# Gather tiles laid out by token, routing in four steps, last-stage loads moved

### What is the reference?

```python
def block(xb):                                     # xb: normalised rows h2, 1024 wide
    q = (xb @ w_q).reshape(-1, 8, 2, 128)          # 8 heads, two half keys
    s = einsum('nhpk,hpek->nhpe', q, sub_keys)     # 128 scores per head and half
    s1, i1 = top_k(s[:, :, 0], 16); s2, i2 = top_k(s[:, :, 1], 16)
    cand = s1[..., :, None] + s2[..., None, :]     # 256 candidates per head
    top_s, pos = top_k(cand, 16)                   # 16 of 16384 experts per head
    g = softmax(top_s)
    act = gelu(einsum('nd,nhkd->nhk', xb, u[idx])) * g
    return einsum('nhk,nhkd->nd', act, v[idx])
x = x + g2 * block(h2)
y = rmsnorm(x, final_norm_g)
```

### What was edited?

- A tile is now laid out by token: partitions 0 to 85 hold one row for each of the 86 tokens, and the 42 partitions left over (`EXTRA`) serve further rows, of tokens 0 to 41 in the first 21 tiles of a half (`phase` 0), of tokens 42 to 83 in the next 21 (phase 1) and of the last two tokens in the 43rd (phase 2). So the rows of h2 that belong to the partitions are three fixed tiles `h2x`, made once: two by copies within SBUF that POOL issues, the third by eight matmuls and a copy of ScalarE. `spread_row`, `pair`, `h_parts` and the clearing of `actz` go.
- Routing goes in four steps of two heads. The first 16 tiles need the first step alone. PE computes scores(0) right behind queries(0), and the other queries beside the routing. Step 1 runs without dots; three dots follow it, and steps 2 and 3 have dots between their pieces. Indices and weights come to the tiles in three pieces (`PIECES`), with selecting matrices from a new input `place`.
- The gather ring has 8 slots, on memory of hT, the slabs and the branch outputs; four of them wait for w_q 2 and 3.
- ScalarE multiplies a prepared weight matrix (`weigh`) with GELU's result, one instruction of 86 columns in place of two of one column.
- Loads: xt, post and norm2 are issued by SP ahead of slab gate3, sk by SP ahead of the first slab of w_q, normf by POOL within the gathers, and each is 128 rows wide.
- At the end the first half of the product is taken when it is ready, the square root's table is loaded ahead, and y is stored in four transfers (80 and 6 rows).

```diff
-for _g in range(2):
-    ORDER += [(_n, 2 * _g + _i) for _i in range(2) for _n in ('w_q', 'qT', 'score')]
+ORDER += [('w_q', 0), ('qT', 0), ('score', 0), ('w_q', 1), ('w_q', 2), ('qT', 1), ('score', 1), 'slot0', ('w_q', 3)]
+ORDER += [('qT', 2), ('score', 2), ('qT', 3), ('score', 3)]
...
-GR = 6
+PIECES = ((0, 16), (16, PAIRS))
+GR = 8
+RING_AT = (0, 1, 6, 7, 2, 3, 4, 5)
...
             queries(0)
-            for g in range(2):
-                c = 2 * g
-                queries(c + 1, 0)
-                queries_T(c)
-                queries(c + 1, 1)
-                scores(c)
...
+            queries_T(0)
+            pe.wait_ge(S("ld_sk"), 16)
+            scores(0)
+            queries(1)
+            queries(2, 0)
+            queries_T(1)
+            queries(2, 1)
+            scores(1)
+            pe.wait_ge(S("ld_place"), 16)
+            by_slot(0)
+            queries(3, 0)
...
+            by_slot(1)
+            for i in range(OWN):
+                pe.wait_ge(S("act_ready"), i + 1)
+                pe.wait_ge(S(f"uv_in{i % GR}"), 16 * (i // GR + 1))
                 for a in range(2):
-                    mm = mm_(ps[0:OWN, a, :], actz[:, i % NZ, z:z + OWN], v_ring[:, i % GR, a * 512:(a + 1) * 512],
+                    mm = mm_(ps[0:OWN, a, :], actz[:, i % NZ, :], v_ring[:, RING_AT[i % GR], a * 512:(a + 1) * 512],
                              start=(i == 0), stop=(i == OWN - 1))
...
@@ scalar
+            query_copy(0)
+            turned_copy(0)
+            score_copy(0)
+            query_copy(1)
+            turned_copy(1)
+            query_copy(2)
+            score_copy(1)
             softmax_exp(0)
+            turned_copy(2)
+            query_copy(3)
+            softmax_exp(1)
...
+            A(rs[:, 7:8], ones[0:OWN, 0:1], ACT.Sqrt)
             root(xt, x3sq, "x3_ready", rs[:, 4:8], "root3")
             for i in range(2):
                 c = slice(i * 512, (i + 1) * 512)
                 act.wait_ge(S("y_ready"), i + 1)
-                act.dma_start(y_out[:, c], h2[:, c]).then_inc(stored, 16)
+                for p in (slice(0, 80), slice(80, OWN)):
+                    act.dma_start(y_out[p, c], h2[p, c]).then_inc(stored, 16)
...
@@ vector
-            dve.wait_ge(S("ld_t"), 16 * 5)
-            TT(xt, xt, post, ALU.add).then_inc(S("xt_ready"), 1)
...
-                STT(out=prod[:, i % 2, :], in0=u_ring[:, i % GR, :], scalar=1.0,
-                    in1=ps[:, b0:b0 + 2, :].rearrange("p a c -> p (a c)"), op0=ALU.mult, op1=ALU.mult,
-                    accum_out=dots[:, i:i + 1]).then_inc(S("dot"), 1)
+                STT(out=prod[:, i % 2, :], in0=u_ring[:, RING_AT[i % GR], :], scalar=1.0, in1=h2x[phase(i)], op0=ALU.mult,
+                    op1=ALU.mult, accum_out=dots[:, i:i + 1]).then_inc(S("dot"), 1)
...
             route(0, lambda: None)
             routing_by_slot(0)
-            route(1, dot)
+            route(1, lambda: None)
+            for _ in range(3):
+                dot()
+            routing_by_slot(1)
+            route(2, dot)
+            route(3, dot)
...
@@ gpsimd
+            pool.wait_ge(S("h2_ready"), 2)
+            low, mid = slice(0, EXTRA), slice(EXTRA, 2 * EXTRA)
+            pool.dma_start(h2x[0][OWN:P, :], h2[low, :]).then_inc(S("ld_rows"), 16)
+            pool.dma_start(h2x[1][0:OWN, :], h2).then_inc(S("ld_rows"), 16)
+            pool.dma_start(h2x[1][OWN:P, :], h2[mid, :]).then_inc(S("ld_rows"), 16)
...
@@ sync
+                if i == SLABS['gate3'][0]:
+                    sp.wait_ge(S("c_lf"), 1)
+                    sp.wait_ge(S("c_kt"), NU)
+                    sp.wait_ge(*full_at(('c', 'tot')))
+                    sp.dma_start(xt_all, xt_in).then_inc(S("ld_own"), 16)
+                    sp.dma_start(post_all, post_in).then_inc(S("ld_own"), 16)
+                    sp.dma_start(norm2_all, rows_in['norm2'].to_broadcast([P, D])).then_inc(S("ld_own"), 16)
+                if i == SLABS['w_q'][0]:
+                    sp.wait_ge(S("branches"), 3)
+                    sp.wait_ge(S("c_stored"), 1)
+                    sp.dma_start(r_sk, sk_in).then_inc(S("ld_sk"), 16)
```

More of the change, by code:

```diff
@@ L179, with phase, piece @@
 PAIRS = OWN // 2
[L180 to L183, removed]
-GR = 6
+EXTRA = P - OWN
+HALF = PH // 2 * TOPK
+SLOTS = PH // 4 * TOPK
+HA, HB = PAIRS // 2, 2 * (PAIRS // 2)
+EXP_AT, IDX_AT, COPY_AT, ROWS_AT = {13: 2, 25: 3}, 28, 32, 8
+PIECES = ((0, 16), (16, PAIRS))
+GR = 8
+RING_AT = (0, 1, 6, 7, 2, 3, 4, 5)
+NZ = 4
+SELECT = 4
+assert HB + 1 == PAIRS and 2 * EXTRA + 2 == OWN and 2 * HA == EXTRA
+def phase(i):
+    t = i % PAIRS
+    return 0 if t < HA else 1 if t < HB else 2
+def piece(i):
+    return 2 if i >= PAIRS else 1 if i >= PIECES[0][1] else 0
 class Carve:
@@ L359, in build_kernel @@
         km = Carve(mem, ra0, rb0)
-        xt, post, g1, sh2, am2, g2, norm2, normf, h2 = (km.take(D, OWN) for _ in range(9))
-        mrgT = km.take(KD * OWN).rearrange("p (k t) -> p k t", k=KD)
+        xt_all = km.take(D)
+        gT, dots, gel = (km.take(2 * PAIRS) for _ in range(3))
+        idxT = km.take(2 * PAIRS).bitcast(U32)
+        rs = km.take(8, OWN)
+        km.at = ra0 + 2048
+        norm2_all = km.take(D)
+        actz, weigh = (km.take(NZ * OWN).rearrange("p (r c) -> p r c", r=NZ) for _ in range(2))
+        mrgT = km.take(KD * OWN).rearrange("p (k t) -> p k t", k=KD)
+        km.at = ra0 + 4608
+        post_all = km.take(D)
+        xt, norm2, post = xt_all[0:OWN], norm2_all[0:OWN], post_all[0:OWN]
+        g1, sh2, am2, g2 = (km.take(D, OWN) for _ in range(4))
+        h2x = [km.take(D)]
+        h2 = h2x[0][0:OWN]
         h2T = km.take(KD * OWN).rearrange("p (k t) -> p k t", k=KD)
         r_sk = km.take(16 * P).rearrange("p (g e) -> p g e", g=16)
[L364 to L370, removed]
         kr = Carve(mem, rb0, mem_words)
@@ L896, in spread_row @@
-            def spread_row(i):
-                if i >= NHB:
-                    pe.wait_ge(S("dot"), i - NHB + 1)
-                pe.wait_ge(S("pair_ready"), i + 1)
-                for a in range(2):
-                    for p in range(2):
-                        mm = mm_(ps[:, 2 + 2 * (i % NHB) + a, :], pair[:, i % NPAIR, :], h_parts[:, p, a * 512:(a + 1) * 512],
-                                 start=(p == 0), stop=(p == 1))
-                mm.then_inc(S("row_spread"), 1)
-            pe.wait_ge(S("h_rest"), 1)
@@ L1684, in _ @@
             gl_end(mC, 2)
+            dve.wait_ge(S("ld_own"), 16 * 3)
+            TT(xt, xt, post, ALU.add).then_inc(S("xt_ready"), 1)
             vv.tensor_copy(d_new, d_T[0][:, :, TOK - 1]).then_inc(S("d_new"), 1)
@@ L2115 @@
     uv = np.concatenate([I['peer_u'][0], I['peer_v'][0]], 1)
+    serves = np.zeros((3, OWN, P), f)
+    e_ = np.arange(EXTRA)
+    serves[0, e_, OWN + e_] = serves[1, EXTRA + e_, OWN + e_] = 1
+    serves[2, 2 * EXTRA + e_ // HA, OWN + e_] = 1
+    main = np.eye(OWN, P, dtype=f)
+    late, to_c = main * (np.arange(OWN) >= EXTRA)[:, None], serves[2] + main * (np.arange(OWN) >= 2 * EXTRA)[:, None]
+    last = np.zeros((P, HA + 1), f)
+    last[0:2 * EXTRA, HA], last[2 * EXTRA:OWN, 0] = 1, 1
+    last[OWN + e_, 1 + e_ % HA] = 1
+    placing = np.zeros((P, SELECT * P + 3 * OWN + HA + 1), f)
+    placing[0:OWN, 0:SELECT * P] = np.concatenate([late, serves[0], serves[1], to_c], 1)
+    placing[:, SELECT * P:] = np.concatenate([(main + serves[i]).T for i in range(3)] + [last], 1)
     feeds = []
```

232 lines of the change are left out of this document (131 added, 101 removed).

### What does the profiler show before the change?

One profiled execution on the slowest core, in us unless ns is written; L12 is line 12 of the kernel. 1 busy time (PEld: TensorE's weight loads), 2 busy tenths in 40 slices (PEclk: granted clock), 3 DMA queues, 4 the chain that ended last, 5 costly groups with the idle time before them and its releaser, 6 DMA issues.

```text
span 963.8 us, 9268 instructions; the slowest of 8 cores (952.5 to 963.8 us)
## 1 busy us (share of the span) xinstructions
PE 810.6 (84%) x3322; PEld 527.5 (55%) x3322; DVE 443.6 (46%) x873; ACT 282.9 (29%) x623; POOL 224.1 (23%) x234
## 2 busy tenths in 40 slices
PE   0489785998999999998987994896789999999992
PEld 0157674888875787755454753664335444444430
DVE  0945665523143423266296232349694433433442
ACT  1260001064114102252664020212344333333332
POOL 1450010026801212031255010001323332233310
PEclk9789999997899998999998987997789999999997
DMA  9889996222245314043233356540999999999991
GB/s 291 283 258 300 336 290 235 88 88 88 88 152 161 124 51 175 1 142 116 103 120 146 128 133 237 175 175 2 324 338 340 339 344 333 338 335 340 338 345 48
DMA packets 29253, 198.74 MB, mean 206 GB/s; under 512 B 3878, under 2 KB 4134, under 8 KB 6296
## 3 DMA queue, kind: packets, MB, share of 16 engines
q0 software_dynamic: 17072, 115.29, 35.8%
q1 hardware_dynamic: 11232, 81.79, 24.4%
q10 hardware_dynamic: 904, 1.08, 0.3%
HBM read 197.06 MB, written 1.01 MB: 206 GB/s over the span
## 4 chain that ended last, share of the span: by engine, by line
PE 39%; DMA 31%; DVE 13%; ACT 6%; issue 5%; POOL 4%; SPq 0%; DVEq 0%; POOLq 0%; ACTq 0%
DMA mem<-uv_in,mem 19%; PE ps L488 11%; PE ps L476 8%; DMA mem<-mods_in 7%; PE ps L917 4%; DVE mem L1287 3%; PE ps L799 3%; DMA mem<-sk_in 3%; PE ps L902 2%; DMA mem<-pos_in 2%; PE ps L716 2%; PE ps L744 1%; PE ps L763 1%; POOL mem L1980 1%; ACT L1081 1%
## 5 line engine op out<-in xcount | busy, mean ns | idle before, releaser
L476 PE MATMUL ps<-mem 128*128 128x256 f32 x768 | 173.4, 387 | 19.6 <-DVE mem L1383 7.2
L476 PEld LDWEIGHTS ps<-mem 128*128 128x128 f32 x768 | 147.8, 194 | 42.2 <-DMA mem<-slabs_in 7.7
L1737 DVE SCALAR_TENSOR_TENSOR mem<-mem,ps 128x1024 f32<-128x1024 f32 x86 | 105.1, 1223 | 139.8 <-DMA mem<-uv_in,mem 133.1
L917 PE MATMUL ps<-mem 128*86 128x512 f32 x344 | 165.5, 604 | 1.1 <-ACT mem L1240 1.1
L488 PE MATMUL ps<-mem 128*86 128x256 f32 x656 | 156.9, 398 | 0.6 <-issue 0.6
L2008 POOL DMA_INDIRECT mem<-uv_in,mem x86 | 80.7, 938 | 283.1 <-DVE mem L1813 103.1
L902 PE MATMUL ps<-h_parts,pair 86*128 86x512 f32 x344 | 112.9, 452 | 29.6 <-DVE mem L1737 27.4
L488 PEld LDWEIGHTS ps<-mem 128*86 128x86 f32 x656 | 105.2, 164 | 44.7 <-issue 9.7
L902 PEld LDWEIGHTS ps<-h_parts,pair 86*128 86x128 f32 x344 | 62.7, 197 | 101.0 <-DVE mem L1737 83.2
L917 PEld LDWEIGHTS ps<-mem 128*86 128x86 f32 x344 | 53.5, 157 | 62.9 <-issue 49.0
L1287 DVE SCALAR_TENSOR_TENSOR mem<-mem 128x1024 f32<-128x1024 f32 x48 | 59.8, 1288 | 42.0 <-DMA mem<-mods_in 42.0
(11 more groups left out here) (344 smaller groups left out, 892.9 us busy)
## 6 DMA issues: line engine op xcount, KB each, us to landing
mem<-slabs_in SPq DMA_DIRECT2D x68, 1024.0 KB, 8.0
mem<-mods_in POOLq DMA_DIRECT2D x16, 1024.0 KB, 14.8
mem<-bf_in SPq DMA_DIRECT2D x4, 1024.0 KB, 15.4
mem<-x_in SPq DMA_DIRECT2D x1, 2048.0 KB, 13.8
mem<-pos_in SPq DMA_DIRECT2D x1, 2048.0 KB, 19.2
mem<-uv_in,mem POOLq DMA_INDIRECT x86, 13.4
mem<-cst_in SPq DMA_DIRECT2D x1, 1323.0 KB, 17.8
mem<-lruw_in POOLq DMA_DIRECT2D x1, 1024.0 KB, 5.4
```

What stands on the lines that cost most here:

```text
L476: mm = mm_(bank(key)[:, i * 256:(i + 1) * 256], hT[:, k, n * P:(n + 1) * P], slab(s + i)[:, k, :], start=(k == 0), stop=(k == KD - 1))
L917: mm = mm_(ps[0:OWN, a, :], actz[:, i % NZ, z:z + OWN], v_ring[:, i % GR, a * 512:(a + 1) * 512], start=(i == 0), stop=(i == OWN - 1))
L1737: STT(out=prod[:, i % 2, :], in0=u_ring[:, i % GR, :], scalar=1.0, in1=ps[:, b0:b0 + 2, :].rearrange("p a c -> p (a c)"), op0=ALU.mult, op ...
```

### What were the times without the change?

| | |
|---|---|
| three runs | 966.08, 981.5 (median), 1028.65 us |
| profiled execution | 965.56 us, its span 963.8 us |
| spans of the cores | 952.5 to 963.8 us |
| granted TensorE clock of the cores | 0.917 to 0.926 |
| busy in the span | PE 84%, DVE 46%, ACT 29%, POOL 23% |
| moved by DMA | 198.74 MB, 206 GB/s on average |

### What did the forecast say?

Gather transfers were taken as the one limit of their stretch, so gains lie before and behind it: last tile at 915.6 plus tail 11.2 gives span 926.8, plus 1.8 gives 928.6 us; range 914 to 950.

### Did it help?

Faster: a run takes 3.2% less time than it did.

The kernel after took 941.04 us (median of 5 runs, 931.1 to 961.15); run beside it, the kernel before took 981.39 us (966.05 to 1028.65). The ratio is **0.9678, 95% interval 0.959 to 0.9765**: 3.2% faster, where 3.8% was forecast (0.9617). The ratio is taken over the undisturbed executions alone (in some executions of either kernel part of the cores runs at a lower clock and the time is longer), so it is not the quotient of the two medians. The profiled execution of after took 941.04 us with a span of 939.3, against the forecast 928.6 and 926.8.

A forecast was written before the change was run, and what follows sets the result against it.

The forecast's parts named there:

- Part 1: Last-stage loads: moving them removes PE's whole idle time before the transposes of the merged rows, 13.6 us off.
- Part 2: First scores: computing them right behind the first queries brings them 18.8 us earlier, 5.2 of it new.
- Part 3: Routing in four steps: first gather at 641.8 against 671.06 us, 29.3 earlier in all, 10.5 from this part.
- Part 4: Gather stage: 266.8 us again plus 1.5 for normf; ring of eight just fits at the start, 0, bound +8.
- Part 5: Tail, last dot to end: 20.4 us less 3.2 and less 6.0 for the store of y, leaving 11.2.
- The sum: All parts together: span 926.8 us against 963.8, time 928.6 us, 3.8% less; chance 0.62.
- B: Gather ring runs dry because VectorE takes dots late in routing; 9.6 us lost, 938 us; chance 0.14.
- C: First gather no earlier than the load wait gives; 15.7 of the 29.3 us lost, 944 us; chance 0.08.
- D: Only the tail or the wait is won, or something equal is paid: 947 to 984 us; chance 0.07.
- E: PE's clock stays low in the gather stage, products at 3.71 us set the pace: 990 us; chance 0.05.

The follow-up runs named there:

- b_y80: Kernel before, with only the store of y split into four transfers (80 and 6 rows per half) instead of two of 86; ratio 0.9934 to the kernel before.
- b_tail: Kernel before, with the whole new tail: split store, square-root table loaded ahead, first half of the product taken when ready; ratio 0.9821 to the kernel before.
- b_wide: Kernel before, with xt, post, norm2 and normf loaded 128 rows wide instead of 86, issuer and place unchanged; ratio 1.0123 to the kernel before.
- b_loads: Kernel before, with the loads moved and widened as in the change; routing, gathers and tail as before; ratio 0.9818 to the kernel before.
- b_all: Kernel before, with moved loads and whole new tail, but old tile layout, two-step routing and ring of six; ratio 0.9771 to the kernel before.
- a_latescore: Kernel after, with PE computing all of query piece 1 ahead of scores(0) again; ratio 0.9728 to the kernel before.
- a_fill: Kernel after, with three dots inside routing's second step and the second piece's move to slots behind three products; ratio 0.9616 to the kernel before.
- a_ring6: Kernel after, with a gather ring of 6 slots instead of 8; ratio 0.96 to the kernel before.
- a_hold: Kernel after, with the first gather held until the second routing step reached slots and three dots moved behind it; ratio 0.9808 to the kernel before.

### Why was the prediction right, and where it was not?

**Part 1, the loads: right in its mechanism, its size in part by luck.** 13.3 us off where 13.6 were forecast. But the 13.65 us of the earlier trace rows is core 4's idle time; over the eight cores of that execution it was 2.1 to 13.8, mean 9.1 (12.8 in b_y80 and 11.6 in b_tail, with the same loads). PE's short waits for slabs just ahead of it fell too, by 1.6 us, and about 2 of the 13.3 lie ahead of anything that waits for these loads (PE starts the matmuls of L791, in the kernel after L817, at 557.4 before and at 555.3 after, in the mean). That the three loads ahead of slab gate3 cost nothing held (no wait ahead of the transposes in any core). The reason for the wait, transfers crowded between 567 and 595, is firmer now than in the prediction: b_wide made the same loads larger in the same place and lost time.

**Part 2, first scores: right; the 2.4 us beyond it belong to part 1.** From transposes to top-16 it was 43.3 us before, 41.1 in b_loads and in b_all, which have the new loads and the old order, and 35.8 after. So the order, with the split of h2 and `pair` gone, gives 5.3 (5.2 forecast; undone in a_latescore, 6.1), and the loads give 2.2. That piece lies right behind the transposes: from the first of them to the first matmul of the output product 4.6 us before, 2.4 after, with the same instructions and no idle time in either. The granted clock makes it. Core 4 of the kernel before, behind its 13.65 idle us, then of the kernel after:

```profile
597.16:601.80 4.64, 4.64 (x25) 4.64 (x26) 2.71 (x6) 1.49 (x3) 0.00 (x0) 0.50 0.00 0
```
```profile
577.65:580.06 2.41, 2.41 (x26) 2.31 (x25) 1.33 (x3) 1.40 (x3) 0.00 (x0) 1.00 0.95 299
```

In b_loads it is 2.4 us at 1.00 too. I had put this to nothing: an idle time of PE that goes takes with it the stretch at half clock that followed it.

**Part 3, routing: right.** 11.6 against 10.5. First gathers stand at 627.7 to 639.4 us on the six cores, mean 634.7, against 641.8. The wait for the exponentials that I expected is there and small:

```profile
630.45 0.18 DVE L1846 TENSOR_REDUCE mem<-mem 86x2 f32<-86x32 f32 x1 [0.90 <-ACT mem L1251]
```

**Part 4, the gather stage: the step that failed.** I wrote "It just fits: 0, with a bound of +8"; it did not fit, and cost about 3.5 us beyond the 1.5 of normf (which no run measures alone). The chain of core 4:

```profile
649.26 0.20 DVE mem L1848
...
649.60 0.60 PE ps L908 x2
...
655.82 0.39 PE ps L914 x2
656.21 12.14 PE ps L944 x24
```

and POOL, whose ninth gather waits for the first slot:

```profile
643.05 0.94 POOL L2075 DMA_INDIRECT mem<-uv_in,mem  x1 [0.30 <-issue]
660.54 1.53 POOL L2075 DMA_INDIRECT mem<-uv_in,mem  x1 [16.54 <-PE ps L944]
```

Eight slots hold 24.8 us of transfers, and the first slot was free 27.4 us after the first gather (633.1 to 660.5), where my numbers gave 20 to 24. VectorE was on time: step 2 ended 16.4 us after the first gather (16 forecast). Late was PE. The 28 small matmuls of the second piece took 6.6 us (649.60 to 656.21), over my upper bound of 5.5, and the first product then took some 4 us. The table by stretches shows the clock: the idle time before the small matmuls, these, and the first product on core 4 of the kernel after; then the small matmuls in a_fill, core 5, which run behind three products:

```profile
646.00:649.60 3.60, 0.00 (x1) 0.03 (x1) 3.36 (x9) 2.39 (x4) 0.00 (x0) 0.50 1.00 325
649.60:656.20 6.60, 6.60 (x29) 6.40 (x30) 3.29 (x6) 2.48 (x9) 0.00 (x0) 0.50 0.99 308
656.20:660.20 4.00, 4.00 (x7) 1.37 (x7) 3.85 (x22) 0.83 (x3) 0.00 (x0) 0.57 0.76 244
```
```profile
658.60:662.20 3.60, 3.60 (x30) 3.40 (x29) 0.00 (x0) 0.00 (x0) 1.16 (x2) 1.00 0.93 303
```

PE had stood without work for 2.2 us, computed 1.1 us of scores and then stood for 3.6 us more; the clock is at its lower level (1.2 GHz, 0.50) from 646.0 on and through all 28 (3.5 and 3.3 us idle on cores 2 and 5, and the same 6.5 us for the 28). At the upper level they take 3.6 us. The transfers fell off (0.99, then 0.76) as the eighth slot filled. So the term was mis-sized by a clock that I had priced for one product (bounds 1.7 to 3.7) and not for the small matmuls together with it. a_ring6 moved the hole and deepened it; a_fill closed it.

But a_fill also shows that this hole is about half of the loss (1.6 to 3 of 5 us), and its depth says the same: 10 us at 240 GB/s on the mean of cores 2 to 7, where the kernel before has 334, are 2.8 us. There is a second stretch, 40 to 60 us behind the first gather, at 298 to 323 GB/s on these cores (mean 313), 302 on the mean in a_fill and 314 in a_hold, where the kernel before has 341: another 1.7 us. Some gathers wait 3 to 4 us for PE's products (L944) there. Routing step 3 between the dots, its exponentials with two table loads of ScalarE (682.8 and 684.3 us on core 4) and the load of normf (675.7) fall together there; no run parts them, and **that share stays open**.

**Part 5, the tail: right**, 11.6 against 11.2, with the store's 6.3 (6.0) measured alone and the rest's 2.3 (3.2, of which 0.3 for `actz`, not in that run) as the difference of two runs. The latency of 1 us in the lower bound of the store is shown by no run by itself.

**The sum**: 36.3 us off the mean span of like cores against 37.0. Part of this agreement is luck: the steps of parts 2 and 3 won 3.5 us more than forecast, 2.2 of them by the clock behind part 1, and part 4 lost 3.5 more. That the profiled time is 941.0 and not 928.6 is chiefly the clock of cores 0 and 1; a median disturbed in the same way was put at 944.

**Rivals.** B (the ring runs dry): half true. It did so once at the start, at a third of B's price, but not by B's mechanism: the dots of steps 3 and 4 kept pace. The Trainium skill's rule on the shared port pair (SBUF — State Buffer, "Who interferes with whom"), which I set against rows 9 and 10, does show in the issues (up to 1.96 us, 8 to 18 of 86 over 1.1), and those two rows were too few to speak against it; it is worth no time here, as the stage with PSUM operands is no shorter. C (first gather held back) and D (no difference) did not come; a_hold shows what C would have cost, 21 us. E (PE's clock stays low): refuted. With PE busy 140 of 210 us the granted clock was 0.97 to 1.00, and the page's 173.7 us for 86 tiles show products of 2.0 us, not 3.71.

### What carries over to other kernels?

When a stage has one limit (here transfers at 335 GB/s), price what stands ahead of it and behind it, piece by piece; each such microsecond arrives nearly in full, as the first scores, the held first gather and the tail did. When an idle time of PE goes, count the stretch at half clock behind it as well (2.2 us here). For a ring that bridges a pause, compare its depth in transfer time (24.8 us) with the whole path to the first free slot, every engine's part at the clock that it will have after its own idle time, not only with the work of the engine that is busiest. A load that waits where all DMA engines are busy is cured by another place in time; making it wider makes it later.

### What was not expected of the hardware?

- The width of a transfer mattered for one queue and not for another: a store of 86 rows from ScalarE took 9.2 us from y ready to the end and one of 80 and 6 rows 6.3 less, while single loads of 86 rows with as many bytes (0.35 MB) from POOL's queue landed 5.9 and 6.2 us after their issue, and 128 rows made them no faster.
- A dot product with both operands in SBUF cost as much as one with an operand in PSUM (1227 and 1223 ns); the other side paid: of 86 gather issues of 0.94 us, 8 to 18 grew to over 1.1 us, as much as 1.96.
- The same 28 small matmuls took 6.6 us at the lower granted clock (0.50), behind 3.6 us without work, and 3.6 us at the upper one, behind products. The transposes and the product behind the merge took 4.64 us at 0.50, behind 13.65 us without work, and 2.41 at 1.00.
